# The opening of a decoder layer with five column blocks instead of three, two of them set aside as partial sums

**Profiler page.** The page is one execution under the profiler, slowest core; times in us unless marked ns, Lnnn a source line. Parts: engine busy times, 40 slices in busy tenths (PEclk is TensorE's granted clock), DMA queues, the critical chain, the costliest instruction groups (busy, mean ns, idle before and its releaser), DMA issues.

```text
span 1902.6 us, 21969 instructions
## 1 busy us (share of the span) xinstructions
PE 1858.5 (98%) x8775; PEld 1556.7 (82%) x8775; DVE 1469.6 (77%) x1569; ACT 857.3 (45%) x1095; POOL 81.8 (4%) x151
## 2 busy tenths in 40 slices
PE   6999999999999999999999999999999999999997
PEld 6887888888888889877788887888888888888895
DVE  5989889898888889965875587677877775676576
ACT  4244443434434444574666546544344434443443
POOL 0001000000000000010000010000000000000000
PEclk9999999999999999999999999999999999999999
DMA  9999999999999999655444454667776755566552
GB/s 368 375 370 356 356 344 341 345 340 352 342 346 343 365 345 331 248 167 174 148 133 133 161 169 158 232 238 242 241 251 238 243 183 199 194 197 211 176 202 78
DMA packets 208677, 486.84 MB, mean 256 GB/s; under 512 B 8560, under 2 KB 29760, under 8 KB 193472
## 3 DMA queue, kind: packets, MB, share of 16 engines
q1 hardware_dynamic: 191648, 365.72, 55.7%
q0 software_dynamic: 16224, 117.47, 16.8%
q10 hardware_dynamic: 704, 2.25, 0.3%
HBM read 483.31 MB, written 2.10 MB: 255 GB/s over the span
## 4 chain that ended last, share of the span: by engine, by line
PE 90%; DVE 5%; DMA 2%; issue 1%; ACT 1%; ACTq 0%; DVEq 0%; POOL 0%; SPq 0%
PE ps_u L1551 10%; PE ps_u L1553 10%; PE ps_u L1552 10%; PE ps_g L1551 9%; PE ps_g L1553 9%; PE ps_g L1552 9%; PE ps_t L1551 4%; PE ps_t L1552 4%; PE ps_t L1553 4%; PE ps_y L1552 4%; PE ps_y L1553 4%; PE ps_y L1551 4%; DVE arena L1267 1%; PE ps_g L1649 1%; DVE w_lo L977 1%
## 5 line engine op out<-in xcount | busy, mean ns | idle before, releaser
L595 ACT ACTIVATE w_hi<-w_raw 128x1024 fp32r<-128x1024 f32 (+2 forms) x604 | 628.6, 1042 | 876.4 <-PE ps_u L1553 307.9
L977 DVE TENSOR_TENSOR w_lo<-w_raw,w_hi 128x1024 fp32r<-128x1024 f32 (+2 forms) x604 | 719.4, 1199 | 353.6 <-ACT w_hi L595 351.6
L1551 PE MATMUL ps_u<-w_hi,xT_hi 128*128 128x512 f32 (+2 forms) x880 | 342.9, 390 | 3.5 <-DVE arena L1033 1.4
L1553 PE MATMUL ps_u<-w_hi,xT_lo 128*128 128x512 f32 (+2 forms) x880 | 338.6, 385 | 0.0
L1552 PE MATMUL ps_u<-w_lo,xT_hi 128*128 128x512 f32 (+2 forms) x880 | 338.4, 385 | 0.0
L1551 PE MATMUL ps_g<-w_hi,xT_hi 128*128 128x512 f32 (+1 forms) x816 | 318.2, 390 | 0.6 <-DVE w_lo L977 0.5
L1553 PE MATMUL ps_g<-w_hi,xT_lo 128*128 128x512 f32 (+1 forms) x816 | 314.6, 385 | 0.0
L1552 PE MATMUL ps_g<-w_lo,xT_hi 128*128 128x512 f32 (+1 forms) x816 | 314.1, 385 | 0.0
L1011 DVE SCALAR_TENSOR_TENSOR arena<-ada_raw,cond,arena 128x2048 f32<-128x2048 f32 x108 | 253.3, 2346 | 4.2 <-DMA ada_raw<-in_ada_w 4.2
L1551 PEld LDWEIGHTS ps_u<-w_hi,xT_hi 128*128 128x128 f32 x880 | 165.2, 188 | 37.0 <-issue 3.1
L1553 PEld LDWEIGHTS ps_u<-w_hi,xT_lo 128*128 128x128 f32 x880 | 165.2, 188 | 31.7
(11 more groups left out here) (316 smaller groups left out, 1895.9 us busy)
## 6 DMA issues: line engine op xcount, KB each, us to landing
w_raw<-in_ffn_w_in SPq DMA_DIRECT2D x157, 1024.0 KB, 6.5
ada_raw<-in_ada_w POOLq DMA_DIRECT2D x112, 1024.0 KB, 6.5
w_raw<-in_ffn_w_out SPq DMA_DIRECT2D x80, 1024.0 KB, 6.5
w_raw<-in_mix_w_in SPq DMA_DIRECT2D x32, 1024.0 KB, 5.1
ada_raw<-in_ada_w SPq DMA_DIRECT2D x32, 512.0 KB, 8.8
arena<-in_ada_w SPq DMA_DIRECT2D x32, 512.0 KB, 9.6
w_raw<-in_mix_w_out SPq DMA_DIRECT2D x16, 1024.0 KB, 5.0
w_raw<-in_ffn_w_in SPq DMA_DIRECT2D x16, 768.0 KB, 5.2
```

The costliest lines, as they stand in the source:

```text
L595: nc.scalar.activation(w_hi[:, u % 4, 0:n, 0:width], w_raw[:, s, 2 * hf:2 * hf + n, 0:width], ACT.Copy).then_inc(hi_done, 3 if g in EARLY_ ...
L977: nc.vector.tensor_tensor(w_lo[:, u % 4, 0:n, 0:width], w_raw[:, s, 2 * hf:2 * hf + n, 0:width], w_hi[:, u % 4, 0:n, 0:width].bitcast(F32) ...
L1551: nc.tensor.matmul(o, a_hi[:, k, rows], w_hi[:, b, c, 0:width], start=start, stop=False)
L1553: ins = nc.tensor.matmul(o, a_lo[:, k, rows], w_hi[:, b, c, 0:width], start=False, stop=stop)
```

**Timings so far.**

| what | value |
|---|---|
| median of the runs | 1903.72 us |
| the profiled execution, its span | 1904.42 us, 1902.6 us |
| TensorE busy (share of the span) | 1858.5 us (98%) |
| VectorE busy | 1469.6 us (77%) |
| ScalarE busy | 857.3 us (45%) |
| DMA | 486.84 MB, mean 256 GB/s |
| GB/s from 40 to 50, 50 to 60, 60 to 70 us | 387, 352, 377 |
| granted clock of TensorE in these three | 0.51, 0.98, 1.00 |
| TensorE's f32 matmul 128x128, 128x256, mean (middle sub-layer) | 272 to 275 ns, 377 to 380 ns |

**Computes.**

```python
cond = silu(c)
mod = cond @ ada_w + ada_b                       # 2048 -> 9 * 2048
sh1, sc1, gt1, sh2, sc2, gt2, sh3, sc3, gt3 = split(mod, 9)
h = rms_norm(x, g_pre) * (1 + sc1) + sh1         # needs sh1, sc1
gate, up = split(h @ ffn1_w_in, 2)               # 2048 -> 2 * 5504
x = x + 0.5 * gt1 * rms_norm((silu(gate) * up) @ ffn1_w_out, g_post)
x = sandwich(x, token_mixer, sh2, sc2, gt2)      # the same frame
x = sandwich(x, swiglu_2, sh3, sc3, gt3)
```

**Patch.** Five blocks are opened instead of three (gate 0, up 0, gate 1, up 1, gate 2), in four strips of four chunks and ten units. Three blocks stay in PSUM as before. The other two share `ps_y`: after its two units of a strip ScalarE copies such a block to SBUF (`save_partial`), and in the next strip TensorE puts it back into PSUM with an identity matmul per row tile (`take_partial`). The order within a strip is kept, resident, kept, resident, resident. The matmuls for the next strip's column sums stand between the products of the strip's ninth unit (`unit_with_sums`), with 16 fillers ahead of it in `ps_y`. In the last strip the order is plain, the fifth block takes `ps_g`, and the first hidden block's transposes stand before it. Weight loads alternate with ada tiles. Behind the opening two groups of the first sub-layer are gone, the order of the first output groups is another, and the later `ada_w` tiles come every 2.2 units, their accumulators and bias starts moved. The diff, cut to its core; the lines that go are those of the kernel above.

```diff
+STRIP_CHUNKS = ((0, 4), (4, 4), (8, 4), (12, 4))
 STRIPS = len(STRIP_CHUNKS)
+OPENING = 5
+KEPT = 3
+BLOCK_COLS = (0, DFF, NB, DFF + NB, 2 * NB)
+STRIP_UNITS = 2 * OPENING
 STRIP_TILES = [2 * n for _, n in STRIP_CHUNKS]
 ADA_PRE = sum(STRIP_TILES)
+MODS_LATER = ((3, 1), (4, 3), (6, 2), (7, 3), (2, 1), (5, 0), (8, 3))
 SUMMED = (3, 4, 6, 7)
 ADA_FFN1, ADA_FFN2 = 0, 6 * KD
+UNIT_FFN1 = [11 * a // 5 for a in range(6 * KD)]
...
+def block_of(s, i):
+    return (3, 0, 4, 1, 2)[i] if s < STRIPS - 1 else i
...
+        even = acc[:, 1, :].rearrange("p (s m n) -> p s m n", s=2, m=2)
+        odd = junk.rearrange("p (s m n) -> p s m n", s=2, m=2)
+        partial = acc[:, 2, :].rearrange("p (e t n) -> p e t n", e=2, t=TILES)
...
+            def first_weights(s, i):
+                q, col, chunk = OPENING * s + i, BLOCK_COLS[block_of(s, i)], STRIP_CHUNKS[s][0]
                 need(sp, lo_done, 2 * (q - 4) + 2)
+                sp.dma_start(w_raw[:, q % 4, :, :], win_v[0][:, chunk:chunk + 4, col:col + NB]).then_inc(w_landed[q % 4], 16)
             for i in range(STRIP_TILES[0]):
                 first_tile(0, i)
             for s in range(STRIPS):
                 more = s + 1 < STRIPS
+                first_weights(s, 0)
                 if more:
                     first_tile(s + 1, 0)
+                first_weights(s, 1)
                 if more:
                     first_tile(s + 1, 1)
                 first_weights(s, 2)
+                if more:
+                    first_tile(s + 1, 2)
+                first_weights(s, 3)
+                if more:
+                    first_tile(s + 1, 3)
+                first_weights(s, 4)
+                for i in range(4, STRIP_TILES[s + 1] if more else 0):
                     first_tile(s + 1, i)
             ffn_loads(0)
...
             for a in range(2, ADA_FFN2):
                 load_ada(a)
+                if a == 2 * KD + 4:
+                    pool.wait_ge(turned_done, 2)
+                    start_acc(2, 1)
+                if a == 3 * KD:
+                    start_acc(5, 0)
...
+            def save_partial(s, e):
+                act.wait_ge(pe_used, STRIP_UNITS * s + 4 * e + 2)
+                nc.scalar.activation(partial[:, e, :, :], ps_y[:, :, :], ACT.Copy).then_inc(partial_saved, 1)
             for s in range(STRIPS):
+                start = STRIP_UNITS * s
                 first_hi(start)
+                first_hi(start + 1)
+                first_xt_hi(2 * s)
+                first_hi(start + 2)
+                first_xt_hi(2 * s + 1)
+                for i in range(3, 6):
                     first_hi(start + i)
+                if s < STRIPS - 1:
+                    save_partial(s, 0)
+                    for i in range(6, STRIP_UNITS):
+                        first_hi(start + i)
+                    save_partial(s, 1)
+            act.wait_ge(pe_used, 8 * OPENING - 8)
             nc.scalar.activation(silu[:, :, :], ps_g[:, :, :], ACT.Silu).then_inc(silu_done, 1)
+            for i in range(6, 9):
+                first_hi(8 * OPENING - STRIP_UNITS + i)
+            act.wait_ge(h_done, 1)
+            act.wait_ge(pe_used, 8 * OPENING - 4)
+            nc.scalar.activation(silu[:, :, :], ps_t[:, :, :], ACT.Silu).then_inc(silu_done, 1)
+            first_hi(8 * OPENING - 1)
             ffn_act(0)
...
+                    part = (even, odd)[k % 2][:, s % 2, :, 0:width]
...
+                start, more = STRIP_UNITS * s, s + 1 < STRIPS
                 first_lo(start)
                 first_lo(start + 1)
                 first_columns(s)
+                if more:
+                    first_ada(s + 1, 0)
+                first_xt_lo(2 * s)
+                first_lo(start + 2)
+                first_xt_lo(2 * s + 1)
+                if more:
                     first_ada(s + 1, 1)
+                first_lo(start + 3)
+                first_lo(start + 4)
+                if not more:
+                    for i in range(5, 8):
+                        first_lo(start + i)
+                    h_mul(0, 0, NB, start + 4)()
+                    first_lo(start + 8)
+                    first_lo(start + 9)
+                    continue
+                first_ada(s + 1, 2)
+                first_lo(start + 5)
+                first_lo(start + 6)
+                first_ada(s + 1, 3)
+                first_lo(start + 7)
+                first_lo(start + 8)
+                first_ada(s + 1, 4)
+                first_lo(start + 9)
+                for i in range(5, STRIP_TILES[s + 1]):
+                    first_ada(s + 1, i)
...
+                    def second_transpose():
+                        transpose_h(1, 4, y0 + 4)
                     pe.wait_ge(ht_lo_done, 1)
+                    pe.wait_ge(h_done, 2)
+                    out_group(g0 + 5, hT_hi, hT_lo, 0, 4, y0)
+                    in_group(g0 + 6, NB, ps_u, {2: [second_transpose]})
+                    pe.wait_ge(ht_lo_done, 2)
+                    out_group(g0 + 7, hT_hi, hT_lo, 0, 4, y0 + 4)
                 else:
                     hidden(1, g0 + 2, NB)
+                for i in range(1 - f, LOOP):
...
+            def column_sum(s, i):
+                (m, c), part = divmod(i // 2, 4), (even, odd)[i % 2]
+                k = STRIP_CHUNKS[s][0] + c
+                return nc.tensor.matmul(ps_y[:, 0, m * KD + k:m * KD + k + 1], part[:, s % 2, m, c * P:(c + 1) * P], ones[:, 0:1],
+                                        start=i % 2 == 0, stop=i % 2 == 1)
+            def sums_free(s):
                 pe.wait_ge(ada_done, first_count(s, STRIP_TILES[s] - 1))
                 need(pe, modcol_done, s)
+            def unit_with_sums(s, pair, v, ps):
+                done = 0
+                for t in range(TILES):
+                    for c in range(2):
+                        k, rows = 2 * pair + c, slice(t * P, (t + 1) * P)
+                        for n, (x, w) in enumerate(((xT_hi, w_hi), (xT_hi, w_lo), (xT_lo, w_hi))):
+                            ins = nc.tensor.matmul(ps[:, t, :], x[:, k, rows], w[:, v % 4, c, :], start=k == 0 and n == 0, stop=False)
+                            for _ in range(2 if n == 2 else 1):
+                                col = column_sum(s, done)
+                                done += 1
+                ins.then_inc(pe_used, 1)
+                col.then_inc(cols_done, 1)
+            def high_first_unit(pair, v, ps, stop):
                 pe.wait_ge(xt_hi_done, pair + 1)
                 for t in range(TILES):
                 for t in range(TILES):
                     for c in range(2):
                         k, rows = 2 * pair + c, slice(t * P, (t + 1) * P)
+                        ins = nc.tensor.matmul(ps[:, t, :], xT_lo[:, k, rows], w_hi[:, v % 4, c, :], start=False, stop=stop and c == 1)
                 ins.then_inc(pe_used, 1)
+            def take_partial(e, ps):
+                for t in range(TILES):
+                    nc.tensor.matmul(ps[:, t, :], ident[:, :], partial[:, e, t, :], start=True, stop=False)
             warm(12, ps_g)
+            sums_free(0)
+            for i in range(16):
+                ins = column_sum(0, i)
+            ins.then_inc(cols_done, 1)
             for s in range(STRIPS):
+                last = s == STRIPS - 1
+                if s:
+                    pe.wait_ge(modcol_done, s + 1)
+                for i in range(STRIP_UNITS):
+                    v, (q, hf) = STRIP_UNITS * s + i, divmod(i, 2)
+                    b, pair = block_of(s, q), 2 * s + hf
+                    ps = (ps_g, ps_u, ps_t, ps_y, ps_g if last else ps_y)[b]
+                    if b == KEPT and hf == 0 and s:
+                        take_partial(0, ps_y)
+                    if b == KEPT + 1 and hf == 0:
+                        if last:
+                            pe.wait_ge(silu_done, 2)
+                            transpose_h(0, 4, 0)
+                        else:
+                            pe.wait_ge(partial_saved, 2 * s + 1)
+                        if s:
+                            take_partial(1, ps)
                     pe.wait_ge(lo_done, v + 1)
+                    if i == STRIP_UNITS - 2 and not last:
+                        pe.wait_ge(partial_saved, 2 * s + 2)
+                        warm(16, ps_y)
+                        sums_free(s + 1)
+                        unit_with_sums(s + 1, pair, v, ps)
+                        continue
+                    if q == 0:
+                        high_first_unit(pair, v, ps, hf == 1 if b == KEPT else pair == KD // 2 - 1)
                         continue
                     pe.wait_ge(xt_lo_done, pair + 1)
+                    unit(xT_hi, xT_lo, 2 * pair, v % 4, 2, NB, lambda t: ps[:, t, :], v // STRIP_UNITS == 0 and hf == 0,
+                         pair == KD // 2 - 1 if b < KEPT else hf == 1).then_inc(pe_used, 1)
             ffn_pe(0)

```

**After the run.** Slower: a run takes 0.58% more time than it did.

The changed kernel takes 1914.99 us (median of 4 runs, 1912.03 to 1918.62) against 1903.89 us: a ratio of 1.0058, 95% interval 1.0046 to 1.0069. It is slower by 0.6%, and above the predicted range. The profiled execution took 1912.03 us, its span is 1910.2 us, against 1904.42 and 1902.6 us before.

What follows compares the result with a forecast made beforehand. TensorE bounds the kernel outside the opening; loads and VectorE pace the opening. Strips of 37.5 us and a last of 32 end the 40th unit near 188, 4 us earlier; less 0.5 us given back: 1900.2 us, range 1893 to 1907.

Steps and rivals of the forecast that it cites:

- the fortieth unit done near 188 us: End of the opening: the last strip begins near 156 us and takes 32 us, so the 40th unit ends 4 us earlier.
- a strip takes 37.5 us: Opening, each strip before the last: VectorE, loads and TensorE all near the limit, taken together as 37.5 us a strip.
- VectorE's 33 us of work: VectorE in a strip: eight tiles of 2.43 us, ten low parts of 1.15 us and 2 us more, 33 us.
- two waits of some 2 us: VectorE in a strip: waits for the column sums and for low parts held up by their four buffers, some 2 us each.
- loads of 35 to 37 us: Loads in a strip: thirteen tiles of 1.05 MB at 372 to 387 GB/s need 35 to 37 us.
- TensorE at 34.5 us: TensorE in a strip: 27 us for units, 3.5 for restoring two partial blocks, 4 for sums and fillers.
- what it buys is the 16 units within time that TensorE had spare: Opening: two more blocks' 16 units, which cost 43.5 us behind 147.87 before, go into TensorE's spare time.
- The price of the restored blocks: TensorE in a strip: restoring two partial blocks, eight products estimated at 0.43 us each, costs 3.5 us.
- The way to the slower side: Opening strips couple VectorE, loads and TensorE, taking 41 us; denser ada stream stalls TensorE: 1911 us; slower had chance 0.22.
- The allowance for the later ada stream: Behind the opening: ada tiles every 2.2 units instead of 2.4 on a busy VectorE; 0.5 us allowed as given back.

**Why the prediction was wrong.**

The prediction took strips of 37.5 us, the fortieth unit done near 188 us (192 before), and a time of 1900.2 us; measured were 1914.99 us.

- **The main cause of the slower time is TensorE's clock.** Ahead of each strip's ninth unit TensorE runs 16 fillers and then idles 1.44 us, until VectorE has finished the last ada tile; in the traced execution the granted clock then fell once from 2.4 to 1.2 GHz (0.72 and 0.60 of full speed in two windows of 10 us), and that strip lasted 46.05 us against 39.15 and 39.65. With 24 fillers, which close the gap, the clock held in all three strips and the time was 1906.06 us, 8.9 us under the changed kernel's 1914.99 and not distinguishable from the kernel before (ratio 1.0005, 0.9995 to 1.0015). The four runs of the changed kernel fit: 1912.0 and 1912.5 us lie 6.0 and 6.4 us above that, 1917.5 and 1918.6 lie 11.4 and 12.6 us above it, and one strip at the low clock costs 6.4 us (46.05 - 39.65); only one of these runs was traced, so the number of slow strips in the others is inferred. The prediction had no term for a falling clock, although the kernel before showed the fall behind such waits in the same stretch (0.50 from 72 to 74 and from 100 to 104 us).
- The Trainium skill, "TensorE: Matmul & The Clock Gate", section "HAM oscillation — how this bites in real kernels", says that waits between short bursts of matmuls let the clock drop, so that each burst starts slow. The runs here agree in kind, with waits for VectorE where the page has waits for DMA: in three traced kernels in which fillers reached up to the ninth unit, all nine of these units ran at full clock; in three in which idle time stood right ahead of a ninth unit with the sums mixed in, six of nine lost it. So a wait did not cost the clock each time.
- **The step "a strip takes 37.5 us" failed at full clock too, by mis-sized terms.** With the clock held the three strips lasted 38.9, 39.7 and 39.7 us. The 37.5 us came from VectorE's 33 us of work and two waits of some 2 us and from loads of 35 to 37 us, with TensorE at 34.5 us (27 for the units, 3.5 for the restored blocks, 4 for sums and fillers). In the second strip with 24 fillers VectorE worked 31.47 us, but waited 8.2 instead of 4: 4.38 us for the column sums, 2.44 us at the longest for a high part, and 1.4 us in short ones. TensorE was busy all of its 39.72 us, since sums and fillers together took 8.9 us and not 4: the sixteen sums 3.6 us (the ninth unit with its sums takes 6.34 us, 73.25 to 79.59 in the changed kernel, against 2.72), and 5.3 us the fillers, which fill TensorE's wait for VectorE's last tile. The sums are no dearer for standing between products: a row of sixteen had taken 3.66 us in the kernel before (67.34 to 71.00). The fortieth unit then ended at 194.58 instead of 188, and in the kernel before the fortieth ended at 192.41: with the clock held nothing is won.
- **The step "what it buys is the 16 units within time that TensorE had spare" was the wrong frame.** Most of that time was not spare: it is one half of a ring in which TensorE waits for VectorE's last tile and VectorE for TensorE's sums. Between the first unit and the fortieth, fillers and waits only went from 18.9 us in the kernel before (13.9 and 5.0) to 15.5 us in the changed one (11.2 and 4.3), while putting the two kept blocks back came anew.
- **The price of the restored blocks was right.** It was estimated at 3.5 us a strip. Leaving them out, so that two hidden blocks are computed from part of their sum, took 1896.32 us with the gap closed by 26 fillers, against 1906.06: 9.7 us for restoring two blocks in three strips, all but fully on the path. Without that work the five-block opening is 0.4% faster than the kernel before (ratio 0.996, 0.9945 to 0.9975); bringing two blocks back from SBUF eats the gain.
- **The way to the slower side named nearly the right time and in the main the wrong reason.** It gave 1911 us by strips of 41 us, from loads, VectorE and TensorE waiting for one another in turn, and by TensorE stalling on the denser ada stream. The three strips averaged 41.6 us, but that is luck: it is one strip slowed by the clock and two of 39.15 and 39.65. VectorE and TensorE do wait for each other in turn. The loads were not what held them: they dropped to 145 GB/s right behind the slow strip, and with VectorE's last four tiles moved ahead of the last low parts its waits for DMA were 0.24 us, twice, in the first strip. Their price of 35 to 37 us a strip was sound, and stands close behind: in the strips of 36.8 us without the restoring they ran at 374 and 365 GB/s with DMA busy throughout (share 1.03 and 1.00).
- The allowance for the later ada stream, one tile every 2.2 units, was not needed: TensorE was busy 100.00 of 100 us behind the opening, with VectorE at 91.42.

**What to carry to other kernels.**

Before moving work into an engine's waiting time, ask what ends each wait: time that is one half of a ring comes back in the next half, and new work on the ring (here 9.7 us of restored sums) is paid in full. Let fillers run right up to what they wait for; here 16 fillers that ended 1.4 us early made the time 8.9 us longer than 24 did. Read the granted clock of each stage before pricing it by full-speed rows.

**What was not expected of the hardware.**

An f32 matmul of one column (128x1) costs as much as an fp32r product of 512 columns: 3.66 us for sixteen in a row against 2.72 us for a unit of twelve products, so 0.229 and 0.227 us each. The first of these rows and the unit behind it, in the timeline of the kernel before:

```profile
67.34 0.38 PE L1774 MATMUL ps_y<-ones,arena 128*128 128x1 f32 x2 [0.69 <-DVE arena L1267]
...
71.00 0.78 PE L1551 MATMUL ps_t<-w_hi,xT_hi 128*128 128x512 f32 x1
```

The first line shown is one sum with two records, and fifteen more such lines lie between the two shown. The estimate ahead of the run with the sums in a row took each record for a sum.

A gap of 1.4 us does not always bring the clock down: with 16 fillers and mixed sums it did in one traced strip of three, with the restoring left out besides in two of three (one of these gaps was 2.17 us), with the sums in a row in all three. How long the low clock lasts differed as well. Where it fell in a ninth unit with mixed sums it lasted 10 to 14 us, which is where the 6.4 us of the slow strip come from; behind the rows of sums, here and in the kernel before, it lasted 3 to 7 us. Why was not tested.
